# One row maximum per head over two neighbouring PSUM banks, in a differential attention

## The diff under test

PSUM is one tensor of eight banks instead of eight tensors. The scores of attention B take two pairs of banks, (0, 1) for even heads and (6, 7) for odd ones, tile t in the bank t of its pair. One reduction over both banks of a head (128 x 2 x 272) writes both columns of maxima, and waits for both scores. Score n waits for the exponential of n - 4, and the slab qa for the fourteenth exponential instead of the fifteenth. Attention A is as before.

```diff
-    T.bank = [ctx.enter_context(nc.psum_tensor(f"bank{n}", [P, WIDE], F32)) for n in range(8)]
+    T.psum = ctx.enter_context(nc.psum_tensor("psum", [P, 8, WIDE], F32))
+    T.bank = [T.psum[:, n, :] for n in range(8)]
...
-B_SUMS, A_SUMS, B_SCORES = (7, 4, 2, 3), (7, 3), (5, 6, 7, 0, 1)
+B_SUMS, A_SUMS, B_SCORES = (7, 4, 2, 3), (7, 3), ((0, 1), (6, 7))
...
     for n in range(16):
         h, t = n // TILES, n % TILES
-        if n >= 5:
-            pe.wait_ge(S.exped, n - 4)
-        scores(n, t, h, (T.qT, T.qT_lo), (T.kbT, T.kT_lo), h // 2, B_SCORES[n % 5])
-    pe.wait_ge(S.exped, 15)
+        if n >= 4:
+            pe.wait_ge(S.exped, n - 3)
+        scores(n, t, h, (T.qT, T.qT_lo), (T.kbT, T.kT_lo), h // 2, B_SCORES[h % 2][t])
+    pe.wait_ge(S.exped, 14)
     slab("qa", KC, ((0,), (1,)))
...
     def exp1(n, t, h, which, b):
-        act.wait_ge(S.maxed, 16 * which + n + 1)
+        act.wait_ge(S.maxed, n // TILES + 1 if which == 0 else 8 + n + 1)
...
     for n in range(16):
-        exp1(n, n % TILES, n // TILES, 0, B_SCORES[n % 5])
+        exp1(n, n % TILES, n // TILES, 0, B_SCORES[n // TILES % 2][n % TILES])
...
-    for n in range(16):
-        max1(n, n % TILES, n // TILES, 0, B_SCORES[n % 5])
+    for h in range(8):
+        b = B_SCORES[h % 2][0]
+        dve.wait_ge(S.scored, 2 * h + 2)
+        dve.tensor_reduce(T.nmax[:, 0, :, h], T.psum[:, b:b + 2, 0:KEYS], AX, ALU.max, negate=True).then_inc(S.maxed, 1)
```

## The program it belongs to

```python
def diff_block(q):
    sc = jnp.einsum('bqhjd,blhjd->bhjql', q, kb).astype(jnp.float32) * scale
    p = jax.nn.softmax(sc, axis=-1)
    w = (p[:, :, 0] - lam * p[:, :, 1]).astype(vb.dtype)
    o = jnp.einsum('bhql,blhe->bqhe', w, vb)
    o = rms_norm(o, subln_g) * (1.0 - lam_init)
```

## Baseline

| | before |
|---|---|
| median of 3 runs | 840.22 us (838.13 to 840.34) |
| the profiled execution | 840.51 us, span 839.2 us |
| TensorE matmul busy | 792.3 us (94%) |
| VectorE busy | 480.5 us (57%) |
| ScalarE busy | 381.9 us (46%) |
| TensorE's share of the chain that ended last | 83% |

### Profiler output for the unedited kernel

The page is one execution under the profiler, slowest core; times in us unless marked ns, Lnnn a source line. Parts: engine busy times, 40 slices in busy tenths (PEclk is TensorE's granted clock), DMA queues, the critical chain, the costliest instruction groups (busy, mean ns, idle before and its releaser), DMA issues.

```text
span 839.2 us, 9468 instructions
## 1 busy us (share of the span) xinstructions
PE 792.3 (94%) x3660; PEld 636.1 (76%) x3660; DVE 480.5 (57%) x682; ACT 381.9 (46%) x576; POOL 118.2 (14%) x130
## 2 busy tenths in 40 slices
PE   6985988899999999999999999999988999999996
PEld 4665775578888888877888888887867888888885
DVE  3668686536555455445675666466485754444433
ACT  3613555527544444436445344274444644444431
POOL 3845143411000000000300000000020101111110
PEclk9998697999999999999999999999999999999999
DMA  8723002348765565553644535345472765556511
GB/s 224 232 78 101 1 1 74 108 136 274 237 189 177 176 190 186 177 149 101 184 162 155 198 104 201 101 126 166 139 248 75 244 207 176 179 174 198 176 51 50
DMA packets 70221, 128.52 MB, mean 153 GB/s; under 512 B 4944, under 2 KB 28672, under 8 KB 70176
## 3 DMA queue, kind: packets, MB, share of 16 engines
q1 hardware_dynamic: 68512, 123.75, 45.4%
q0 software_dynamic: 1424, 4.02, 2.0%
q10 hardware_dynamic: 240, 0.15, 0.1%
HBM read 126.85 MB, written 1.05 MB: 152 GB/s over the span
## 4 chain that ended last, share of the span: by engine, by line
PE 83%; DVE 8%; POOL 3%; ACT 3%; DMA 2%; issue 1%; SPq 0%; DVEq 0%; ACTq 0%
PE bank L345 68%; PE bank L388 3%; DMA w_raw<-in_w_in 2%; PE bank L655 2%; PE bank L759 1%; PE bank L607 1%; DVE stat L1216 1%; POOL rope_gain L1692 1%; PE bank L558 1%; DVE maps L1372 1%; PE bank L412 1%; PE bank L478 1%; POOL stat L1660 1%; ACT maps L849 1%; PE bank L699 1%; PE bank L459 1%
## 5 line engine op out<-in xcount | busy, mean ns | idle before, releaser
L1173 DVE TENSOR_TENSOR w_lo<-w_raw,w_hi 128x1024 fp32r<-128x1024 f32 x219 | 267.2, 1244 | 158.9 <-ACT w_hi L807 157.4
L807 ACT ACTIVATE w_hi<-w_raw 128x1024 fp32r<-128x1024 f32 x232 | 239.1, 1060 | 166.8 <-PE bank L345 136.6
L345 PE MATMUL bank<-w_hi,h_hi 128*128 128x512 f32 (+1 forms) x656 | 264.5, 403 | 10.2 <-DVE w_lo L1173 4.6
L345 PE MATMUL bank<-w_lo,h_hi 128*128 128x512 f32 (+1 forms) x656 | 260.9, 398 | 0.0
L345 PE MATMUL bank<-w_hi,h_lo 128*128 128x512 f32 (+1 forms) x656 | 260.5, 397 | 0.0
L345 PEld LDWEIGHTS bank<-w_hi,h_hi 128*128 128x128 f32 x656 | 125.3, 191 | 42.0 <-DVE w_lo L1173 6.1
L345 PEld LDWEIGHTS bank<-w_hi,h_lo 128*128 128x128 f32 x656 | 125.3, 191 | 29.8
L345 PEld LDWEIGHTS bank<-w_lo,h_hi 128*128 128x128 f32 x656 | 125.5, 191 | 27.9
L345 PE MATMUL bank<-w_hi,ffn_hi 128*128 128x512 f32 x208 | 65.7, 397 | 0.4 <-DVE q_rows L1567 0.4
L345 PE MATMUL bank<-w_lo,ffn_hi 128*128 128x512 f32 x208 | 65.6, 397 | 0.0
L345 PE MATMUL bank<-w_hi,ffn_lo 128*128 128x512 f32 x208 | 65.6, 396 | 0.0
(11 more groups left out here) (255 smaller groups left out, 825.8 us busy)
## 6 DMA issues: line engine op xcount, KB each, us to landing
w_raw<-in_w_in SPq DMA_DIRECT2D x78, 512.0 KB, 4.7
w_raw<-in_w_down SPq DMA_DIRECT2D x54, 512.0 KB, 3.3
w_raw<-in_w_up SPq DMA_DIRECT2D x32, 512.0 KB, 3.7
w_raw<-in_w_gate SPq DMA_DIRECT2D x44, 256.0 KB, 2.9
w_raw<-in_w_up SPq DMA_DIRECT2D x44, 256.0 KB, 3.1
w_raw<-in_w_out SPq DMA_DIRECT2D x16, 512.0 KB, 4.3
w_raw<-in_w_branch_a SPq DMA_DIRECT2D x4, 512.0 KB, 4.8
w_raw<-in_w_branch_b SPq DMA_DIRECT2D x4, 512.0 KB, 4.6
```

Of the source, the lines that this page charges most:

```text
L345: mm = pe.matmul(bank[b][:, 0:width], x[:, kc, t * P:(t + 1) * P], y[:, h * width:(h + 1) * width], start=first and n == 0, stop=last and ...
L807: act.activation(T.w_hi[:, k % SLOTS, :], T.w_raw[:, k % RAW_SLOTS, :], ACT.Copy).then_inc(S.w_rounded, 1)
L1173: dve.tensor_tensor(T.w_lo[:, k % SLOTS, :], T.w_raw[:, k % RAW_SLOTS, :], T.w_hi[:, k % SLOTS, :], ALU.subtract).then_inc(S.w_cut, 1)
```

## On the chip

The edit cost 0.64% of the run time.

The changed kernel takes 844.92 us (median of 5 runs, 844.21 to 846.27), the kernel before 840.08 us (5 runs, 838.13 to 840.34). The ratio is 1.0064, with a 95% interval of 1.0049 to 1.0079, so the change costs 4 to 7 us. The profiled execution after has a span of 843.6 us, 4.4 us more than before.

A forecast was written before the change was run, and what follows sets the result against it. The prediction took attention B's 3.17 us loop, replacing ScalarE, to set the pace: three loops after the first exponential at 88.14, the qa product starts at 98.78, 4.1 us late; 840.2 + 4.1 = 844.3 us, range 841.3 to 846.3.

The forecast's parts named there:

- the rest of the kernel passes the delay on as it is: After the qa product starts: nothing was seen that gives the delay back, so 4.1 us is added whole to 840.2.
- the next product: The qa product after attention B's scores: waits for head 6's second tile, starting at 98.78 instead of 94.69, 4.1 us later.
- From an exponential's start to the score it frees: First term of attention B's loop: an exponential's start to the score it releases, 0.64 us.
- Both scores of a head: Second loop term: a head's two scores use the same 64 rows and follow each other at half clock, 1.76 us.
- The maximum of 544 elements: Third loop term: one VectorE maximum over both tiles, estimated at 0.72 us, between 0.45 us and twice that.
- The step to the next exponential: Last loop term: from the maximum to the next exponential on ScalarE, 0.05 us.
- The turn: Attention B's whole loop for two heads: 3.17 us, replacing ScalarE's 1.94 us of exponentials as what sets the pace.
- The first exponential: Start of attention B's exponentials: at 88.14, after both scores (87.37), the 0.72 us maximum and 0.05 us.
- VectorE's saved instructions were worth nothing: Attention B's maxima: the change saves VectorE eight instructions, which nobody waits for.
- The forecast's strongest way to a smaller loss: TensorE's clock rises before the later qa product starts, shrinking it by up to 2 us: 842.2 us; within 0.3% had chance 0.19.

## Afterwards

### Why the prediction was right, and where it missed

The forecast was 844.3 us, and 844.92 us was measured. The direction, the stage and most of the size came by the forecast route; one step, that the rest of the kernel passes the delay on as it is, missed by about 0.9 us in the traces, and part of that miss is what is left of two larger ones of opposite sign.

**The main cause.** The changed kernel is slower because attention B's scores, maxima and exponentials became one closed loop of 3.15 us for two heads, while ScalarE needs only four exponentials of 0.49 us, 1.9 us, in that time. A turn begins when an exponential frees the first bank of a pair. The next head in that pair then needs both its scores, 1.74 us, and the one maximum over both, 0.73 us, before its first exponential can start. The stage from the first score to the next product grew from 9.08 to 13.09 us, and ScalarE, which had waited 2.3 us for its first maximum and for none after it, now waits 1.17 us in each of three turns. With a maximum for each tile over the same four banks the stage was 9.54 us; with the joint maximum over five banks it was 11.05. So 0.46 us belong to the missing bank, 1.97 us to the joint maximum, and 1.58 us to the two together. These figures are net of 0.48 us that the change gave back, because the product now starts after the fourteenth exponential instead of the fifteenth. Five banks let a head's first score be done before its second bank comes free; four in pairs put both scores into the loop.

**The terms of the loop, forecast and measured.** From an exponential's start to the score it frees: 0.64 against 0.63 us (87.64 to 88.27). Both scores of a head: 1.76 against 1.76 (88.27 to 90.03). The maximum of 544 elements: an estimate of 0.72 against 0.72 to 0.73. The step to the next exponential: 0.05 against 0.03. The turn: 3.17 against 3.15. The first exponential came 2.53 us after the first score, as forecast, and the next product 13.09 us after it, forecast 13.17.

**The maximum.** One reduction of 272 elements took 0.44 us, and the forecast put the double one at 0.72 us, between that and twice that. No row picked 0.72 between those bounds; the bounds themselves, four times in the sum, would have given 843.2 to 845.0 us. The trace gives 0.29 us for 272 elements more, so about 0.15 us is paid once for an instruction. The Trainium skill ("VectorE: DVE Perf Modes", the section on the TRN2 errata) gives 120 cycles plus one cycle for each element at 0.96 GHz for an operand in PSUM, an estimate of 0.41 and 0.69 us here. The measured 0.44 and 0.73 us are 5 to 7% above it and decide; the step of 0.29 us for 272 elements more agrees with the 0.28 us of that estimate. With two short maxima behind the same wait the stage was 11.94 us, so the longer instruction accounts for 1.15 us of the delay. It does less work in all, and yet the first exponential of a head waits longer for it.

**VectorE's saved instructions were worth nothing**, as forecast: VectorE made eight reductions instead of sixteen and waited 7.2 us for scores in this stage.

**The step that missed: nothing changes behind the stage.** The forecast took the delay through at its size, 4.1 us. In the two traces the product behind the stage took 14.09 us instead of 13.74, and the stretch from its end to the attention's output product 0.63 us more.

The first is TensorE's clock. It stood at 0.50 (1.2 GHz) through the scores in both kernels, and rose while the product ran: between 99 and 100 before, about 5 us after the product's start, and between 103 and 104 after, about 5.5 us. The forecast's strongest way to a smaller loss, that the clock might rise before the later product starts, did not come about here; the clock took back nothing and cost a little more. That it could have gone the other way shows in the kernel with two short maxima behind the wait for both scores, where the clock rose about 4 us after the start and the product took 13.13 us. The Trainium skill ("TensorE: Matmul & The Clock Gate", Part 1) says that the point at which the clock rises differs between runs of one kernel. No run here shows that for one kernel; the six traces, each of another kernel, have 13.13 to 14.19 us for the same 48 matmuls.

The second is the difference of two larger ones in attention A, from its first score to the output product. The stretch before and after (us, busy us of TensorE's matmul, its weight load, VectorE, ScalarE and GpSimd, then TensorE's clock):

```profile
124.97:163.30 38.33, 32.85 (x144) 19.09 (x144) 22.20 (x49) 20.75 (x50) 15.29 (x7) 0.82 0.21 69
```

```profile
128.80:167.79 38.99, 35.60 (x143) 20.68 (x144) 19.20 (x49) 21.05 (x50) 15.29 (x7) 0.74 0.22 68
```

What TensorE waited for VectorE in that stretch, before and after (us in total, times, longest):

```profile
PE bank L478 <- DVE maps L1372: 5.5, 3, 3.0
```

```profile
PE psum L479 <- DVE maps L1375: 3.4, 2, 3.0
```

For the same matmuls TensorE was busy 2.75 us longer, at a mean clock of 0.74 instead of 0.82, and it waited 2.1 us less for VectorE's multiplications. The forecast held neither. That they left only 0.66 us in these two traces, and the total so near the forecast, is luck.

**How the total follows the stage.** In one trace of each kernel, the kernel before needs 753.6 us from the first score to the end of the span. With four banks and tile maxima this was 753.9 (stage +0.46), with two maxima behind the wait for both 755.6 (+2.86), with the joint maximum over five banks 756.5 (+1.97), and with the change 758.5 (+4.01). These follow the stage within about 1 us. With one matmul for a score it was 761.7, 8.1 us more for a stage that is only 1.11 us longer: there attention A took 43.90 us instead of 38.33, at a mean clock of 0.64. So the total of a single execution holds what attention A does as well as what the stage costs.

### What to carry to other kernels

A merged instruction waits for its last input and holds back its first output. Before merging, write the loop from freeing a buffer to freeing it again, with both ends of the merged work in it, and compare it with what the engine that sets the pace needs in the same time. Here fewer buffers cost 0.46 us and the longer link 1.97, and together they cost 4.01; and saving work on an engine that waits in that stage brought nothing.

### What the runs showed of the hardware

TensorE's clock behind this stage takes different courses from one execution to the next, and the time goes with it by more than the change costs. In the run with one matmul for a score the clock stood at 0.50 to 0.52 from 130 to 145 and at 0.50 again from 155 to 170, with a mean of 0.64 over 125 to 170, where the kernel before had 0.85. Its stretch 160 to 165, and the same stretch of the kernel before:

```profile
160.00:165.00 5.00, 5.00 (x15) 2.38 (x15) 0.83 (x2) 2.87 (x4) 3.47 (x2) 0.50 0.03 5
```

```profile
160.00:165.00 5.00, 5.00 (x24) 3.12 (x24) 1.76 (x2) 3.80 (x8) 4.44 (x2) 1.00 0.33 101
```

TensorE shows as busy throughout in both, at 0.50 in one and 1.00 in the other, and from the end of the qa product to the output product of attention it needed 60.4 us instead of 54.9. The kernel before shows such a spread too: of 19 executions beside these runs, the fifteen at a mean granted clock of 0.968 to 0.974 took 837.9 to 841.1 us, and the four at 0.960 to 0.964 took 843.3 to 846.9 us.

Two short VectorE multiplications in attention A take 0.63 us alone, and 4.02 us when GpSimd's subtractions run beside them. The kernel before, VectorE and GpSimd in the timeline:

```profile
139.81 4.02 DVE L1372 TENSOR_SCALAR maps<-maps,rden 128x272 f32<-128x272 f32 x2
```

```profile
138.96 4.71 POOL L1664 TENSOR_TENSOR w_lo<-w_raw,w_hi 128x1024 fp32r<-128x1024 f32 x2 [3.40 <-ACT w_hi L807]
```

and the same multiplications in the changed kernel, where the nearest GpSimd subtractions lay from 136.63 to 138.98 and from 145.43 on:

```profile
141.60 0.63 DVE L1375 TENSOR_SCALAR maps<-maps,rden 128x272 f32<-128x272 f32 x2
```

Two of these long multiplications lie on the chain of the kernel before and one on that of the changed kernel. Of the six traces, the two with the lowest mean clock over 125 to 170 (0.77 and 0.64) have one on the chain and the other four (0.81 to 0.85) have two. Which of the two brings about the other is not shown.
